# The down projection of a streaming encoder step moved behind all other matrices and cut by output columns

## The chip, the cores and the metric

The kernel runs on the 8 cores of one Trainium2 chip, each core on its own tokens. The metric is the device time in microseconds of the slowest core. TensorE (PE) multiplies, VectorE (DVE), ScalarE (ACT) and GpSimd (POOL) do the elementwise work, SyncE (SP) issues the weight loads.

## The reference, cut to what matters

```python
def trunk(x, conv_states, ...):                  # DEPTH = 1, D_MODEL = 1024, D_FF = 2816
    mo, c_new, v_rows = mixer(rmsnorm(x, norm_mix[l]), ...)   # w_in, w_s, conv, w_pa, w_pb, w_o
    x = x + mo
    x = x + swiglu(rmsnorm(x, norm_ffn[l]), w_gate[l], w_up[l], w_down[l])
    return rmsnorm(x, norm_final), ...

def swiglu(x, w_gate, w_up, w_down):
    return (jax.nn.silu(x @ w_gate) * (x @ w_up)) @ w_down

def rmsnorm(x, g):
    xf = x.astype(jnp.float32)
    r = lax.rsqrt(jnp.mean(xf * xf, axis=-1, keepdims=True) + EPS)
    return (xf * r).astype(x.dtype) * g
```

All inputs are float32: 512 prompt rows and 32 sample rows, 72 rows of their own on each core.

## The kernel before

Every core streams all weights once, as 73 slabs of 1 MB (`ORDER`, numbers 0 to 72; 128 partitions by 2048 columns, `SLAB`). SP issues the loads in slab order (L302) into a ring of 6 raw slots (`RAW`); the load of slab n waits until DVE is done with slab n-6 (L299). Float32 products are made of three passes: ACT casts a slab to its high part (`w_hi`, L521), DVE subtracts to get the low part (`w_lo`, L663), and PE adds the activations' high and low parts times `w_hi` (L330, L331) and the high part times `w_lo` (L335). `w_hi` and `w_lo` are rings of 4 slabs. A slab is worked on in two halves; the first two and the last three slabs (`FIRST_FINE`, `LAST_FINE`) in four pieces. A cast waits until PE has used the half 8 places before it (`half_used`).

Each engine's order is written out by hand and each engine works its queue strictly in that order. ACT and DVE make splits ahead of their other work: before DVE waits for a block of PE's, it makes `AHEAD` (3) or `AHEAD_SOON` (2) halves more than the block ends at (`high_to`, `low_to`, `block_there`).

The feed-forward part goes over six blocks of hidden columns: five of 512 and one of 256 (block 5, `FFN_LAST`). For block b, PE makes gate and up (2 slabs each; 1 each in block 5), ACT the SiLU (L543), DVE the product `hidden` (`make_h`, L850), PE turns it (`turn_h`, L384), ACT and DVE split it (`split_turn`). `down(b)`, two slabs of `w_down` with 256 rows each, runs after `up` of block b+1 and adds into `acc`, two PSUM banks of 512 columns. So the order of slabs at the end is gate 4 (62, 63), up 4 (64, 65), down 3 (66, 67), gate 5 (68), up 5 (69), down 4 (70, 71), down 5 (72). In block 5 the turn of block 4 comes ahead of gate 5, and the turn of block 5 behind the first slab of down 4. The split halves of `hidden` lie in two alternating buffers.

When PE is done, DVE adds the residual (`x2 + acc`, L863), ACT squares it with an accumulated sum (L638), takes the root (L643), DVE refines the inverse root (L686 to L688), POOL and DVE have multiplied by the final gain (L942, L868), and ACT and DVE scale one half each (L646, L874). Two DMAs store the halves.

```python
def make_h(b):
    block_there(f"up{b}", AHEAD_SOON if b == FFN_LAST else AHEAD)   # low_to(block_end(name) - 1 + ahead)
    dve.wait_ge(silu_done, b + 1)
```

Of the kernel before, what the change touches and what calls it, by code (L numbers as in the profile page):

```python
# [6 lines left out]
F32R = mybir.dt.float32r  # L7
ALU = mybir.AluOpType
# [8 lines left out]
P = 128  # L17
# [22 lines left out]
FFN_BLOCKS = -(-D_FF // W)  # L40
FFN_LAST = FFN_BLOCKS - 1


def slab_order():

    order = []

    def whole(matrix, c, width=W):
        rows = SLAB // width * P
        for r in range(0, D, rows):  # L50
            order.append([(matrix, r, rows, c, width)])

    def down(b):
        for r in range(b * W, min((b + 1) * W, D_FF), 2 * P):
            order.append([("w_down", r, 2 * P, 0, D)])
# [29 lines left out]
def in_slab(name):  # L85
# [6 lines left out]
UP = [last_slab("w_up", b * W) for b in range(FFN_BLOCKS)]  # L92
DOWN = [last_slab("w_down", row=min((b + 1) * W, D_FF) - 2 * P) for b in range(FFN_BLOCKS)]
FFN_WIDTH = [min(W, D_FF - b * W) for b in range(FFN_BLOCKS)]
WO = last_slab("w_o") - 3


# [59 lines left out]
def trunk_kernel(nc, slabs, x_t, cols, ws_t, bs_rows, ln_g, ln_b, norm_final, y_out, conv_out, v_out):  # L157
    ctx = ExitStack()
    with ctx:
# [7 lines left out]
        xt = sb("xt", [P, KD, P])  # L167
        xg_hi = sb("xg_hi", [P, KD, P], F32R)
        xg_lo = sb("xg_lo", [P, KD, P], F32R)
        x_tok = sb("x_tok", [P, D])  # L170
# [19 lines left out]
        a_hi, a_lo = (sb(f"a_{n}", [P, KD, OWN], F32R) for n in ("hi", "lo"))  # L190
        b_hi, b_lo = (sb(f"b_{n}", [P, KD, OWN], F32R) for n in ("hi", "lo"))
        m_hi, m_lo = (sb(f"m_{n}", [P, KD, OWN], F32R) for n in ("hi", "lo"))
        ident = sb("ident", [P, P])
# [10 lines left out]
        factor = sb("factor", [P, 1])  # L204
        squares = sb("squares", [OWN, 2])
        first_msq = sb("first_msq", [OWN, 1])
# [3 lines left out]
        x2_hi, x2_lo = a_hi, a_lo  # L210
        h_hi, h_lo = (t[:].rearrange("p (s k) n -> p s k n", s=2) for t in (b_hi, b_lo))
        gf = lng
# [32 lines left out]
        ga_done, gb_done, pa_taken = sem("ga_done"), sem("gb_done"), sem("pa_taken")  # L245
        m_made, x2_made, x3_made = sem("m_made"), sem("x2_made"), sem("x3_made")
        silu_done, h_made, acc_done = sem("silu_done"), sem("h_made"), sem("acc_done")
# [19 lines left out]
        def pair(t):  # L267

            n, k = int(t[-1]), KS
            if t[0] == "h":  # L270
                k = blocks_of(t)
                return h_hi[:, n % 2, 0:k, :], h_lo[:, n % 2, 0:k, :]
            hi, lo = {"a": (a_hi, a_lo), "B": (b_hi, b_lo), "m": (m_hi, m_lo)}[t[0]]
            return hi[:, n * KS:(n + 1) * KS, :], lo[:, n * KS:(n + 1) * KS, :]
# [4 lines left out]
        def half(n):  # L279
            return slice(n * W, (n + 1) * W)  # L280

        block = ctx.enter_context(nc.Block())
# [31 lines left out]
        def _(pe):  # L314
            def products(out, hi, lo, n, at, width, ks, first_k, last_k, there=None):

                size = SLAB // pieces(n)  # L320
                per = size // width
                for g in range(0, len(ks), per):
                    columns = [(k, slice(at + i * width, at + (i + 1) * width)) for i, k in enumerate(ks)][g:g + per]
                    piece = columns[0][1].start // size

                    pe.wait_ge(hi_ready, pieces_to(n - 1) + piece + 1)
                    for k, c in columns:
                        if there:
                            there(k)
                        pe.matmul(out, hi[:, k], w_hi[:, n % RING, c], start=k == first_k, stop=False)  # L330
                        pe.matmul(out, lo[:, k], w_hi[:, n % RING, c], start=False, stop=False)  # L331

                    pe.wait_ge(lo_ready, pieces_to(n - 1) + piece + 1)
                    for k, c in columns:
                        done = pe.matmul(out, hi[:, k], w_lo[:, n % RING, c], start=False, stop=k == last_k)  # L335
                    if (piece + 1) * size % (SLAB // 2) == 0:
                        done.then_inc(half_used if n < SLABS - 1 else acc_done, 1)

# [133 lines left out]

            def down(b, behind_first=None):
                pair_there(f"h{b}")
                n0 = DOWN[b] - FFN_WIDTH[b] // (2 * P) + 1
                for s in range(FFN_WIDTH[b] // (2 * P)):
                    n = n0 + s
                    for c in range(2):
                        products(acc[0:OWN, c, :], h_hi[:, b % 2], h_lo[:, b % 2], n, c * SLAB // 2, W,
                                 range(2 * s, 2 * s + 2), 0 if b == 0 else None, 1 if b == FFN_LAST else None)  # L480
                    if s == 0 and behind_first:
                        behind_first()

            for b in range(1, FFN_BLOCKS):
                if b < FFN_LAST:
                    whole(f"gate{b}", GATE[b], x2_hi, x2_lo, OWN, lambda: turn_h(b - 1))
                    whole(f"up{b}", UP[b], x2_hi, x2_lo, OWN)
                    down(b - 1)
                else:
# [21 lines left out]
        def _(act):  # L511
# [115 lines left out]
            for b in range(FFN_BLOCKS):  # L627
# [7 lines left out]
            act.activation(root[0:OWN], eps[0:OWN], ACT.Sqrt).then_inc(root_table, 1)  # L635
            for n in range(2):
                act.wait_ge(x3_made, n + 1)
                act.activation(silu[:, n, :], x2[0:OWN, half(n)], ACT.Square, accum_out=squares[:, n:n + 1]).then_inc(squared, 1)  # L638

            act.wait_ge(squared, 2)  # L640
            act.wait_ge(msq_ready, 4)
            act.wait_ge(root_table, 1)
            act.activation(root[0:OWN], squares[:, 1:2], ACT.Sqrt, bias=first_msq[:, 0:1], scale=1.0 / D).then_inc(root_ready, 1)  # L643
            act.wait_ge(y_gained, 1)
# [6 lines left out]
        def _(dve):  # L651
# [205 lines left out]
            split_turn(f"h{FFN_LAST}", AHEAD_SOON)  # L857
            low_to(2 * SLABS - 1)


            for n in range(2):
                dve.wait_ge(acc_done, n + 1)
                dve.tensor_tensor(x2[0:OWN, half(n)], x2[0:OWN, half(n)], acc[0:OWN, n, :], ALU.add).then_inc(x3_made, 1)  # L863
            dve.wait_ge(squared, 1)
            dve.tensor_scalar(first_msq[:], squares[:, 0:1], 1.0 / D, EPS, ALU.mult, ALU.add).then_inc(msq_ready, 1)
            dve.wait_ge(gf_ready, 1)
            dve.wait_ge(x3_made, 2)
            dve.tensor_tensor(y[:, half(1)], x2[0:OWN, half(1)], gf[0:OWN, half(1)], ALU.mult)  # L868
            dve.wait_ge(msq_ready, 4)
            dve.wait_ge(squared, 2)  # L870
            dve.tensor_scalar(msq_eps[0:OWN], squares[:, 1:2], 1.0 / D, first_msq[:, 0:1], ALU.mult, ALU.add)
            inverted(4, OWN).then_inc(factor_ready, 1)
            dve.wait_ge(factor_ready, 1)
            dve.tensor_scalar(y[:, half(1)], y[:, half(1)], factor[0:OWN, 0:1], None, ALU.mult).then_inc(y_made, 1)  # L874

        @block.gpsimd
        def _(pool):
# [61 lines left out]
            pool.tensor_scalar(gf[0:OWN, :], gf[0:OWN, :], -0.5, None, ALU.mult).then_inc(gf_ready, 1)  # L939
            pool.wait_ge(gf_ready, 1)  # L940
            pool.wait_ge(x3_made, 1)
            pool.tensor_tensor(y[:, half(0)], x2[0:OWN, half(0)], gf[0:OWN, half(0)], ALU.mult).then_inc(y_gained, 1)  # L942

# [99 lines left out]
```

## Time and profile before

| | us |
|---|---|
| median of three runs | 258.16 (257.94 to 259.37) |
| the profiled execution | 256.62 |
| its span on the slowest core (core 6) | 254.6 |
| spans of the eight cores | 248.7 to 254.6 |
| PE, DVE, ACT busy on core 6 | 222.8, 214.2, 178.8 |
| moved by DMA | 77.95 MB, mean 306 GB/s |

Times in the rows are microseconds from the first instruction of the core. The profiled execution's time is 2.0 us more than the span of its slowest core. PE's busy time is modelled, and matmuls overlap; the distance between their starts is the better measure of its pace.

### The profile page before, as it was taken

The page shows a single profiled execution, that of the slowest core. Times are in us where ns is not written, and L with a number is a line of the kernel's source. Part 1 is how long each engine was busy: PE and PEld are TensorE (multiplying, and loading weights), DVE is VectorE, ACT ScalarE, POOL GpSimd, SP SyncE. Part 2 cuts the span into 40 slices and gives each one's busy share as a digit, 9 for nine tenths or more (in the row PEclk, how much of TensorE's full clock was granted, in tenths as well). Part 3 has the DMA queues.
Part 4 walks back from the last instruction along what each step waited for, and adds up shares of the span by engine and source line. Part 5 has one row for each costly group of instructions (what it writes and reads, how often), then busy time and mean ns, then how long its engine had stood idle before and what let it go on. Part 6 is the DMA issues. An engine that isn't in the chain of part 4 may idle for free.

```text
span 254.6 us, 2908 instructions; the slowest of 8 cores (248.7 to 254.6 us)
## 1 busy us (share of the span) xinstructions
PE 222.8 (88%) x986; PEld 134.0 (53%) x986; DVE 214.2 (84%) x252; ACT 178.8 (70%) x226; POOL 33.9 (13%) x29
## 2 busy tenths in 40 slices
PE   1487798884999997889999997999999999999990
PEld 1274464452676654446665554566666644555850
DVE  0566886899999899779998999999888778788894
ACT  3457975976666883769763888986676675676983
POOL 5000600036050298000000000000000000000001
PEclk9999999999999999999999999999999999999999
DMA  6999999999999999999999999999999999999801
GB/s 88 304 289 326 336 319 322 345 345 333 323 311 304 335 341 319 317 341 283 290 344 342 341 338 332 348 332 336 338 340 338 337 341 324 332 341 301 316 7 46
DMA packets 12438, 77.95 MB, mean 306 GB/s; under 512 B 1708, under 2 KB 1708, under 8 KB 3720
## 3 DMA queue, kind: packets, MB, share of 16 engines
q1 hardware_dynamic: 11892, 77.22, 92.5%
q0 software_dynamic: 304, 0.36, 0.4%
q10 hardware_dynamic: 228, 0.18, 0.2%
q8 instruction: 8, 0.13, 0.2%
q14 instruction: 6, 0.05, 0.1%
HBM read 77.42 MB, written 0.34 MB: 305 GB/s over the span
## 4 chain that ended last, share of the span: by engine, by line
DMA 40%; PE 26%; DVE 22%; ACT 5%; issue 4%; SPq 1%; ACTq 0%
DMA w_raw<-in_slabs_dram 40%; DVE w_lo L663 17%; PE z L335 7%; PE z L330 7%; PE z L331 7%; ACT w_hi L521 4%; PE acc L335 1%; DVE hidden L850 1%; PE acc L330 1%; PE acc L331 1%; PE acc L420 1%; DVE a_lo L826 1%; PE turn_ps L384 1%; SPq L302 1%; DVE stats L694 0%
## 5 line engine op out<-in xcount | busy, mean ns | idle before, releaser
L663 DVE TENSOR_TENSOR w_lo<-w_raw,w_hi 128x1024 fp32r<-128x1024 f32 (+1 forms) x156 | 184.0, 1224 | 27.9 <-ACT w_hi L521 27.6
L521 ACT CAST w_hi<-w_raw 128x1024 fp32r<-128x1024 f32 (+1 forms) x156 | 146.6, 993 | 41.4 <-DMA w_raw<-in_slabs_dram 38.7
L330 PE MATMUL z<-w_hi,xg_hi 128*72 128x512 f32 (+2 forms) x112 | 46.5, 415 | 9.4 <-ACT w_hi L521 9.4
L331 PE MATMUL z<-w_hi,xg_lo 128*72 128x512 f32 (+2 forms) x112 | 45.2, 404 | 0.0
L335 PE MATMUL z<-w_lo,xg_hi 128*72 128x512 f32 (+2 forms) x112 | 37.8, 413 | 8.2 <-DVE w_lo L663 7.5
L330 PE MATMUL z<-w_hi,a_hi 128*72 128x512 f32 (+1 forms) x112 | 42.0, 380 | 0.4 <-ACT w_hi L521 0.3
L331 PE MATMUL z<-w_hi,a_lo 128*72 128x512 f32 (+1 forms) x112 | 41.7, 378 | 0.0
L335 PE MATMUL z<-w_lo,a_hi 128*72 128x512 f32 (+1 forms) x112 | 33.1, 383 | 1.5 <-DVE w_lo L663 1.4
L330 PEld LDWEIGHTS z<-w_hi,xg_hi 128*72 128x72 f32 (+2 forms) x112 | 17.4, 155 | 21.3 <-ACT w_hi L521 12.0
L335 PEld LDWEIGHTS z<-w_lo,xg_hi 128*72 128x72 f32 (+2 forms) x112 | 15.9, 154 | 23.0 <-DVE w_lo L663 16.5
L331 PEld LDWEIGHTS z<-w_hi,xg_lo 128*72 128x72 f32 (+2 forms) x112 | 17.4, 156 | 8.1
L335 PEld LDWEIGHTS z<-w_lo,a_hi 128*72 128x72 f32 x112 | 14.7, 141 | 12.6 <-DVE w_lo L663 6.3
L942 POOL TENSOR_TENSOR u<-x_tok,lng 72x512 f32<-72x512 f32 x1 | 1.3, 1270 | 146.8 <-DVE x_tok L863 146.8
L330 PEld LDWEIGHTS z<-w_hi,a_hi 128*72 128x72 f32 x112 | 15.8, 141 | 9.3 <-issue 1.3
L331 PEld LDWEIGHTS z<-w_hi,a_lo 128*72 128x72 f32 x112 | 15.9, 142 | 8.1
L330 PE MATMUL acc<-w_hi,b_hi 128*72 128x512 f32 x44 | 17.4, 396 | 0.2 <-ACT w_hi L521 0.2
L331 PE MATMUL acc<-w_hi,b_lo 128*72 128x512 f32 x44 | 17.3, 394 | 0.0
L335 PE MATMUL acc<-w_lo,b_hi 128*72 128x512 f32 x44 | 15.0, 400 | 0.3 <-DVE w_lo L663 0.2
L335 PEld LDWEIGHTS acc<-w_lo,b_hi 128*72 128x72 f32 x44 | 5.8, 141 | 5.6 <-DVE w_lo L663 2.5
L330 PEld LDWEIGHTS acc<-w_hi,b_hi 128*72 128x72 f32 x44 | 6.2, 141 | 4.6 <-issue 0.7
L331 PEld LDWEIGHTS acc<-w_hi,b_lo 128*72 128x72 f32 x44 | 6.2, 142 | 3.6
L716 DVE SCALAR_TENSOR_TENSOR xg_lo<-xt,col,xg_hi 128x128 fp32r<-128x128 f32 x8 | 2.4, 350 | 6.1 <-ACT xg_hi L573 6.1
(119 smaller groups left out, 173.4 us busy)
## 6 DMA issues: line engine op xcount, KB each, us to landing
w_raw<-in_slabs_dram SPq DMA_DIRECT2D x68, 1024.0 KB, 13.4
w_raw<-in_slabs_dram SPq DMA_DIRECT2D x8, 512.0 KB, 14.1
w_raw<-in_slabs_dram SPq DMA_DIRECT2D x4, 256.0 KB, 13.9
xt<-in_x_t_dram SPq DMA_DIRECT2D x2, 256.0 KB, 6.1
ws<-in_ws_t_dram POOLq DMA_DIRECT2D x1, 288.0 KB, 10.4
out_y_dram<-u SPq DMA_DIRECT2D x1, 144.0 KB
out_y_dram<-u ACTq DMA_DIRECT2D x1, 144.0 KB
col<-in_cols_dram ACTq DMA_DIRECT2D x1, 36.0 KB, 3.6
```

The lines of the kernel that those rows point to most:

```text
L302: sp.dma_start(w_raw[:, slot, at:at + size], slabs[n][:, at:at + size]).then_inc(loaded, 16)
L330: pe.matmul(out, hi[:, k], w_hi[:, n % RING, c], start=k == first_k, stop=False)
L331: pe.matmul(out, lo[:, k], w_hi[:, n % RING, c], start=False, stop=False)
L335: done = pe.matmul(out, hi[:, k], w_lo[:, n % RING, c], start=False, stop=k == last_k)
L384: last = pe.transpose(out[:, j, :], src[0:rows, j * P:(j + 1) * P], ident[0:rows, 0:rows])
L420: last = pe.matmul(out, ws[:, g, :], v[:, g * P:(g + 1) * P], start=True, stop=True)
L521: act.copy(w_hi[:, s % RING, at], w_raw[:, s % RAW, at]).then_inc(hi_ready, 1)
L663: dve.tensor_tensor(w_lo[:, s % RING, at], w_raw[:, s % RAW, at], fbits(w_hi[:, s % RING, at]), ALU.subtract).then_inc(lo_ready, 1)
L716: dve.scalar_tensor_tensor(xg_lo[:, k, :], xt[:, k, :], col[:, NORM_MIX + k:NORM_MIX + k + 1], fbits(xg_hi[:, k, :]), ALU.mult, ALU.subtra ...
L826: dve.scalar_tensor_tensor(x2_lo[:, k, :], turn_bank(f"x{n}")[:, j, :], col[:, NORM_FFN + k:NORM_FFN + k + 1], fbits(x2_hi[:, k, :]), ALU. ...
L850: dve.scalar_tensor_tensor(hidden[:, b % 2, 0:width], z[0:OWN, bank(f"up{b}"), 0:width], r_2[0:OWN, 0:1], silu[:, b % 2, 0:width], ALU.mul ...
L942: pool.tensor_tensor(y[:, half(0)], x2[0:OWN, half(0)], gf[0:OWN, half(0)], ALU.mult).then_inc(y_gained, 1)
```

## The change

All of `w_down` comes after all gate and up slabs, as slabs 62 to 72. It is cut by output columns: 512, then 256, then 256 (`FINAL_PARTS`), and within a part by the 22 tiles of 128 hidden rows (`KF`), so a part needs the turned `hidden` of all six blocks. The halves of all blocks are kept: they take the space of the scaled inputs and of the two mixer buffers, which are free by then (`act_hi`, `act_lo`). Gate 5 and up 5 become slabs 60 and 61. `down(b)` no longer stands between the blocks. The residual goes into PSUM by a float32 product with the identity: parts 0 and 1 behind up 0, part 2 behind the turn of block 5. ACT squares a part straight from PSUM as soon as PE has done it, with the table of the root loaded ahead; DVE multiplies parts 0 and 1 by the gain while slabs still arrive. Behind the last product only part 2 is squared, and DVE makes its output and scales part 1; ACT scales part 0 (columns 0 to 511). POOL's multiplication goes. The turn of block 5 stands behind the second `w_down` slab and is split with `AHEAD` in place of `AHEAD_SOON`. `make_h` is not touched.

```diff
+KF = D_FF // P
+FINAL_PARTS = ((0, W), (W, W // 2), (W + W // 2, W // 2))
-    down(FFN_LAST)
+    down()
-    f"h{FFN_LAST}": 2 * (UP[FFN_LAST] + 1) + 1,
+    f"h{FFN_LAST}": 2 * (DOWN + 1) + 1,
...
+            def residual(n):
+                at, out = final(n)
+                pe.matmul(out, ident[0:OWN, 0:OWN], x2[0:OWN, at], start=True, stop=False)
+            def down(n):
+                size = SLAB // pieces(n)
+                for piece in range(pieces(n)):
+                    tiles = [(k, *final(part), c) for k, part, c in units(n) if c // size == piece]
+                    pe.wait_ge(hi_ready, pieces_to(n - 1) + piece + 1)
+                    for k, _, out, c in tiles:
+                        at = slice(c, c + out.shape[1])
+                        pe.matmul(out, h_hi[:, k], w_hi[:, n % RING, at], start=False, stop=False)
+                        pe.matmul(out, h_lo[:, k], w_hi[:, n % RING, at], start=False, stop=False)
+                    pe.wait_ge(lo_ready, pieces_to(n - 1) + piece + 1)
+                    for k, _, out, c in tiles:
+                        ...
...
+            residual(0)
+            residual(1)
             for b in range(1, FFN_BLOCKS):
                 if b < FFN_LAST:
                     whole(f"gate{b}", GATE[b], x2_hi, x2_lo, OWN, lambda: turn_h(b - 1))
                     whole(f"up{b}", UP[b], x2_hi, x2_lo, OWN)
-                    down(b - 1)
                 else:
                     turn_h(b - 1)
                     bank_there(f"gate{b}")
                     part(f"gate{b}", GATE[b], x2_hi, x2_lo, OWN, range(KD), 0, FFN_WIDTH[b])
                     bank_there(f"up{b}")
                     part(f"up{b}", UP[b], x2_hi, x2_lo, OWN, range(KD), 0, FFN_WIDTH[b])
-                    down(b - 1, lambda: turn_h(FFN_LAST))
-            down(FFN_LAST)
+            pair_there(f"h{FFN_LAST - 1}")
+            for n in range(DOWN, SLABS):
+                if n == DOWN + KF // KS:
+                    pair_there(f"h{FFN_LAST}")
+                down(n)
+                if n == DOWN + 1:
+                    turn_h(FFN_LAST)
+                    residual(2)
...
-            split_turn(f"h{FFN_LAST}", AHEAD_SOON)
+            split_turn(f"h{FFN_LAST}")
+            act.activation(root[0:OWN], eps[0:OWN], ACT.Sqrt).then_inc(root_table, 1)
+            for n in range(2):
+                high_to(part_end(n) - 1 + AHEAD)
+                act.wait_ge(half_used, part_end(n))
+                ...
+                square(n)
             high_to(2 * SLABS - 1)
+            act.wait_ge(acc_done, 1)
+            square(2)
...
+            for n in range(2):
+                low_to(part_end(n) - 1 + AHEAD)
+                dve.wait_ge(squared, n + 1)
+                at, x = final(n)
+                dve.tensor_tensor(y[:, at], x, gf[0:OWN, at], ALU.mult).then_inc(y_gained, 1)
             low_to(2 * SLABS - 1)
-            for n in range(2):
-                dve.wait_ge(acc_done, n + 1)
-                dve.tensor_tensor(x2[0:OWN, half(n)], x2[0:OWN, half(n)], acc[0:OWN, n, :], ALU.add).then_inc(x3_made, 1)
...
+            at, x = final(2)
+            dve.scalar_tensor_tensor(y[:, at], x, factor[0:OWN, 0:1], gf[0:OWN, at], ALU.mult, ALU.mult)
+            at, _ = final(1)
+            dve.tensor_scalar(y[:, at], y[:, at], factor[0:OWN, 0:1], None, ALU.mult).then_inc(y_made, 1)
```

## Rows read from the trace of the kernel before

**Rows 1.** Page: busy time by engine; tenths of 40 equal slices.
```profile
PE 222.8 (88%) x986; PEld 134.0 (53%) x986; DVE 214.2 (84%) x252; ACT 178.8 (70%) x226; POOL 33.9 (13%) x29
PEclk9999999999999999999999999999999999999999
DMA  6999999999999999999999999999999999999801
```

**Rows 2.** Chain that ended last, core 6, from 200: start, duration, what.
```profile
209.82 1.06 ACT w_hi L521
...
210.90 0.03 DVE w_lo L663
...
212.04 0.74 DVE hidden L850
...
213.99 15.17 DMA w_raw<-in_slabs_dram
...
229.24 1.06 ACT w_hi L521
...
231.47 0.74 DVE hidden L850
232.21 1.14 DVE w_lo L663
...
233.40 0.69 PE acc L335 x2
234.09 0.25 PE turn_ps L384 x4
234.34 0.12 PE z L330
...
240.00 0.23 PE acc L330
...
242.79 0.13 PE turn_ps L384 x2
```

**Rows 3.** DMA, core 6, 236 to 246 in 40 slices of 0.25 us: busy tenths.
```profile
DMA  9989999899999998895432210000000000000000
```

**Rows 4.** Timeline, core 6, end: start, duration, what [idle before].
```profile
248.53 0.68 DVE L863 TENSOR_TENSOR x_tok<-x_tok,acc 72x512 f32<-72x512 f32 x1 [0.72 <-PE acc L335]
249.25 0.63 ACT L638 ACTIVATE silu<-x_tok 72x512 f32<-72x512 f32 x1 [0.68 <-DVE x_tok L863]
250.97 0.48 DVE L874 TENSOR_SCALAR u<-u,factor 72x512 f32<-72x512 f32 x1
251.03 0.72 ACT L646 ACTIVATE u<-u,factor 72x512 f32<-72x512 f32 x1 [0.73 <-DVE factor L688]
251.48 0.40 SPq L308 DMA_DIRECT2D out_y_dram<-u  x1
251.78 0.58 ACTq L648 DMA_DIRECT2D out_y_dram<-u  x1
```

**Rows 5.** Timeline, ACT, core 6: casts of slabs 59, 61, 69, SiLUs of both widths.
```profile
203.69 1.06 ACT L521 CAST w_hi<-w_raw 128x1024 fp32r<-128x1024 f32 x1 [0.71 <-DMA w_raw<-in_slabs_dram]
204.65 0.68 ACT L543 ACTIVATE silu<-z,r 72x512 f32<-72x512 f32 x1
209.82 1.05 ACT L521 CAST w_hi<-w_raw 128x1024 fp32r<-128x1024 f32 x1 [0.51 <-DMA w_raw<-in_slabs_dram]
235.35 1.05 ACT L521 CAST w_hi<-w_raw 128x1024 fp32r<-128x1024 f32 x1 [1.29 <-DMA w_raw<-in_slabs_dram]
238.84 0.47 ACT L543 ACTIVATE silu<-z,r 72x256 f32<-72x256 f32 x1
```

**Rows 6.** Timeline, PE, core 6: a long gap; the turns of blocks 0 to 2.
```profile
62.96 0.69 PE L335 MATMUL z<-w_lo,xg_hi 128*76 128x512 f32 x2 [1.71 <-DVE w_lo L663]
...
164.25 0.63 PE L335 MATMUL z<-w_lo,a_hi 128*72 128x512 f32 x2
165.43 0.47 PE L384 MATMUL turn_ps<-ident,hidden 72*128 72x72 f32 x4 [0.55 <-DVE hidden L850]
182.38 0.42 PE L384 MATMUL turn_ps<-ident,hidden 72*128 72x72 f32 x4
199.32 0.42 PE L384 MATMUL turn_ps<-ident,hidden 72*128 72x72 f32 x4
```

**Rows 7.** Line L420, float32 products: ns min/median/max, first and last start.
```profile
L420 PE MATMUL acc<-v,ws x16: 271/273/273, 72.2 to 73.8; 128*72 128x128 f32 x16
```

**Rows 8.** Stretches, cores 3, 4: PE, PEld, DVE, ACT, POOL busy, PEclk, DMA, GB/s.
```profile
96.00:99.00 3.00, 1.90 (x9) 0.79 (x7) 3.00 (x3) 0.00 (x0) 2.90 (x2) 1.00 1.04 350
99.00:101.30 2.30, 1.15 (x4) 0.53 (x5) 0.86 (x3) 1.91 (x3) 2.30 (x1) 1.00 0.96 335
101.30:104.70 3.40, 3.40 (x12) 2.07 (x11) 3.40 (x5) 2.90 (x4) 0.28 (x1) 0.50 1.03 316
...
19.60:21.60 2.00, 0.05 (x2) 0.03 (x1) 1.05 (x4) 1.12 (x2) 0.00 (x0) 1.00 0.87 274
...
23.00:26.40 3.40, 3.40 (x9) 2.60 (x10) 2.81 (x7) 3.39 (x6) 2.13 (x2) 0.50 0.99 347
```

**Rows 9.** Cores: span and mean granted clock of cores 4 and 6.
```profile
core 4: 252.8 us, clock 0.991
...
core 6: 254.6 us, clock 0.998
```

More of the change, by code:

```diff
@@ L51, in whole, with down @@
             order.append([(matrix, r, rows, c, width)])
-    def down(b):
-        for r in range(b * W, min((b + 1) * W, D_FF), 2 * P):
-            order.append([("w_down", r, 2 * P, 0, D)])
+    def down():
+        columns = [(k, c, width) for c, width in FINAL_PARTS for k in range(KF)]
+        slab, room = [], SLAB
+        for k, c, width in columns:
+            if slab and slab[-1][3:] == (c, width):
+                matrix, r, rows, _, _ = slab.pop()
+                slab.append((matrix, r, rows + P, c, width))
+            else:
+                slab.append(("w_down", k * P, P, c, width))
+            room -= width
+            if room == 0:
+                order.append(slab)
+                slab, room = [], SLAB
     for name in IN_ORDER:
@@ L92, with part_end, units @@
 UP = [last_slab("w_up", b * W) for b in range(FFN_BLOCKS)]
-DOWN = [last_slab("w_down", row=min((b + 1) * W, D_FF) - 2 * P) for b in range(FFN_BLOCKS)]
+DOWN = UP[-1] + 1
 FFN_WIDTH = [min(W, D_FF - b * W) for b in range(FFN_BLOCKS)]
 WO = last_slab("w_o") - 3
+def part_end(n):
+    columns = sum(width for _, width in FINAL_PARTS[:n + 1])
+    return 2 * DOWN + -(-columns * KF // (SLAB // 2))
+def units(n):
+    out, at = [], 0
+    for _, row, rows, c, width in ORDER[n]:
+        part = [first for first, _ in FINAL_PARTS].index(c)
+        for k in range(row // P, (row + rows) // P):
+            out.append((k, part, at))
+            at += width
+    return out
 TURN_AT = {
@@ L190, in trunk_kernel, with turned_tiles @@
         a_hi, a_lo = (sb(f"a_{n}", [P, KD, OWN], F32R) for n in ("hi", "lo"))
-        b_hi, b_lo = (sb(f"b_{n}", [P, KD, OWN], F32R) for n in ("hi", "lo"))
-        m_hi, m_lo = (sb(f"m_{n}", [P, KD, OWN], F32R) for n in ("hi", "lo"))
+        def turned_tiles(first, tiles, rows):
+            return (t[:, first:first + tiles * rows].rearrange("p (k n) -> p k n", k=tiles) for t in (act_hi, act_lo))
+        xg_hi, xg_lo = turned_tiles(0, KD, P)
+        b_hi, b_lo = turned_tiles(KD * P, KD, OWN)
+        m_hi, m_lo = turned_tiles(KD * (P + OWN), KD, OWN)
+        h_hi, h_lo = turned_tiles(0, KF, OWN)
         ident = sb("ident", [P, P])
@@ L204, in trunk_kernel @@
         factor = sb("factor", [P, 1])
-        squares = sb("squares", [OWN, 2])
+        squares = sb("squares", [OWN, 3])
         first_msq = sb("first_msq", [OWN, 1])
@@ L280, in half, with final @@
             return slice(n * W, (n + 1) * W)
+        def final(n):
+            c, width = FINAL_PARTS[n]
+            at = acc[0:OWN, n, 0:width] if n < 2 else z[0:OWN, bank(f"gate{FFN_LAST - 1}"), 0:width]
+            return slice(c, c + width), at
         block = ctx.enter_context(nc.Block())
@@ L336, in products @@
                     if (piece + 1) * size % (SLAB // 2) == 0:
-                        done.then_inc(half_used if n < SLABS - 1 else acc_done, 1)
+                        done.then_inc(half_used, 1)
+            def residual(n):
[12 more added lines that the diff above has]
+                    for k, _, out, c in tiles:
+                        at = slice(c, c + out.shape[1])
+                        done = pe.matmul(out, h_hi[:, k], w_lo[:, n % RING, at], start=False, stop=k == KF - 1)
+                    if (piece + 1) * size % (SLAB // 2) == 0:
+                        done.then_inc(half_used if (n, piece) != (SLABS - 1, pieces(n) - 1) else acc_done, 1)
             def bank_there(name):
@@ L471, in _ @@
             part("up0", WO + 7, x2_hi, x2_lo, OWN, high)
[L473 to L482, printed above, removed]
+            residual(0)
+            residual(1)
             for b in range(1, FFN_BLOCKS):
@@ L631, in _, with square @@
                 take(f"gate{b}", silu[:, b % 2, 0:FFN_WIDTH[b]], OWN, ACT.Silu, silu_done, r_2[0:OWN, 0:1])
[L632 removed]
+            split_turn(f"h{FFN_LAST}")
+            act.activation(root[0:OWN], eps[0:OWN], ACT.Sqrt).then_inc(root_table, 1)
+            def square(n):
+                at, x = final(n)
+                act.activation(silu[:, 0, 0:x.shape[1]], x, ACT.Square, scale=D ** -0.5,
+                               accum_out=squares[:, n:n + 1]).then_inc(squared, 1)
+            for n in range(2):
+                high_to(part_end(n) - 1 + AHEAD)
+                act.wait_ge(half_used, part_end(n))
+                if n == 1:
+                    act.wait_ge(squared, 1)
+                square(n)
             high_to(2 * SLABS - 1)
[L635 to L638 removed]
+            act.wait_ge(acc_done, 1)
             act.wait_ge(squared, 2)
+            square(2)
+            act.wait_ge(squared, 3)
             act.wait_ge(msq_ready, 4)
             act.wait_ge(root_table, 1)
[L643 removed]
+            act.activation(root[0:OWN], squares[:, 2:3], ACT.Sqrt, bias=first_msq[:, 0:1]).then_inc(root_ready, 1)
             act.wait_ge(y_gained, 1)
```

30 lines of the change are left out of this document (11 added, 19 removed).

## The prediction

> **What bounds the kernel now.** I read the page first. DMA is at 9 tenths or more in nearly every slice up to the last three, PE, DVE and ACT are at 88%, 84% and 70% [rows 1]. So up to the feed-forward part the time is that of the loads, and the change moves no byte: slab n still is 1 MB, and slab 61 should land when it landed before, whatever lies in it.
>
> The end is another stage. The loads of core 6 are practically over at 240.75, with stragglers to 243.6 [rows 3], yet the last product ends at 248.51, where DVE's residual starts [rows 4]. The chain of waits says why: from 233.40 on it is PE back to back, with no wait in it [rows 2]. PE therefore has a backlog, and what set it is the start of that run: PE could go on at 233.40 only when DVE, which had made `hidden` of block 4 in between, had the low half of slab 67. From there on PE's own pace decides. That pace is read from the distance of starts: 12 products of 512 columns take 240.00 to 242.79, so 2.79 us for a slab; the 48 of 256 columns in gate 5 and up 5 take 234.34 to 240.00, so 2.83 for a slab [rows 2]. From the last product to the end of the span it is 254.6 - 248.51 = 6.1 us: residual add, square, root, inverse root, scaling, store [rows 4].
>
> **The tail that the change shortens.** Residual add and its hand-over, 248.53 to 249.25: 0.72 gone. The last square covers 256 columns in place of 512; the SiLUs of these two widths, from PSUM too, take 0.47 and 0.68 [rows 5], so 0.21 gone. The root and what follows stay. On DVE one scaling (0.48) becomes a product of 256 columns from PSUM and a scaling of 256, about 0.47 + 0.25, so SP's store leaves some 0.24 later; but the store of ACT's half leaves 0.3 after SP's and its issue takes 0.18 longer [rows 4], which covers it. If that cover were gone it would cost at most 0.24. Sum for the tail: -0.92.
>
> **What is moved into the stream.** ACT's table and root, two squares (0.68 and 0.47) with their sums, DVE's two gain products (about 0.7 and 0.45) now stand between splits. They are bounded by what PE does meanwhile: each square is reached when PE still has the 3 halves (4.2 us) made ahead, and it holds ACT for under 1 us, so they cost 0 while PE is behind; if PE kept up with the loads instead, they would delay it by up to about 1 us each. They stand behind the last load's slot release, so SP is not touched. POOL's product ran beside ACT's square and gives nothing.
>
> **PE gets work, too.** The residual products are in float32. The mixer's float32 products show two instructions each, 16 in 1.6 us between first and last start, so 0.107 us apart for 128 columns [rows 7]: 0.21 us for 128 columns, 0.85 for 512, 0.43 for 256. Parts 0 and 1 (1.28) stand behind up 0; there PE waited for `hidden` of block 0, 0.55 by the row and 0.7 by the distance of starts [rows 6], which hides as much of them. Take +0.6 us on PE's arrival later. Part 2 (0.43) stands in the final run and counts in full.
>
> **Where PE stops instead.** This is the step that decides. `make_h` is untouched: DVE makes `hidden` of block 4 only when it has made three halves past up 4. Before, those were the two slabs of down 3, and PE had both of them to work on ahead of the turn. Now the next slabs are gate 5 (60) and up 5 (61), and the turn of block 4 stands ahead of gate 5. So PE must wait, right behind up 4 (slab 59), until slab 61 has landed, ACT has cast its first half, DVE has subtracted, and `hidden` is made. The rows have this very sequence on slab 61: cast at 209.82 [rows 5], low half at 210.90, `hidden` from 212.04 to 212.78 [rows 2]; then it was block 3, now it is block 4. PE would start its turn at about 212.84 (a hand-over takes some 0.05, as from 249.21 to 249.25 [rows 4]).
>
> When would PE be there? From block 0's turn PE runs at its own pace: turns lie 16.95 and 16.94 apart for six slabs [rows 6]. Now 15 slabs follow slab 44 up to slab 59: 165.43 + 0.6 + 15 x 2.79 + 4 turns of 0.25 = 208.9. (Slab 59 was cast at 203.69 [rows 5]; with some 4 us from cast to last product, loads would allow 207.7.) So PE stands idle from 208.9 to 212.84, 3.9 us. Queued behind its wait are gate 5, up 5 and all 11 slabs of `w_down`; ACT's split of block 4, and behind it the cast of slab 61's second half, wait too, until about 213.5.
>
> From 212.84: turn 0.25, gate 5 and up 5 5.66, 5.5 slabs in 512 columns 15.35, 5.5 in 256 columns 15.57, turn of block 5 0.13, residual 0.43. PE ends at 250.23, against 248.51: +1.72. No load stands in the way: slab 69 was cast at 235.35 [rows 5], and PE would take it at about 239. The load of slab 67 was issued at 213.99, as soon as DVE was done with 61, and landed 15.17 later [rows 2]; DVE now gets there some 2 us later, which still has it cast before PE wants it at about 233.4.
>
> **The clock.** In the traced run the granted clock was 1.00 (2.4 GHz) on core 6 in every slice [rows 1]. On core 3 it was 0.50 (1.2 GHz) from 101.30 to 104.70, after PE had been busy only 3.05 of 5.3 us (96.00 to 101.30), and on core 4 from 23.00 to 26.40, soon after PE had done nothing for 2.0 us [rows 8]. A stop of 3.9 us is longer than either, so I expect the clock to fall in it or right behind it. In such a stretch of 3.4 us PE does half the work, a loss of 1.7 us; less, where part of the stretch falls in the stop itself. Bounds: 0 (it does not fall) to 1.7 (the whole stretch is spent working, as on cores 3 and 4); I take 1.4, near the rows, since the fall need not wait for the end of the stop. All that follows on PE is the path, so it counts in full.
>
> The Trainium skill, TensorE: Matmul & The Clock Gate, section HAM oscillation — how this bites in real kernels, tells the same: an idle gap in PE's work gets its clock halved again, and the time lost is half of the throttled time. By that page the 3.4 us of the rows would cost 1.7, and the sum would be +2.5 in place of +2.2. The traced stretches of cores 3 and 4 agree with it.
>
> **Sum.** -0.92 + 1.72 + 1.4 = +2.2 us on core 6. The other cores show the same chain, and core 4, the next, is 1.8 us behind [rows 9]; a core whose loads come later stops PE longer, so the slowest stays the slowest. 256.62 + 2.2 = 258.8 for the profiled execution; the median of the runs is 258.16, so 260.4 there (+0.85%).
>
> **Rivals.**
> 1. The stop comes, the clock stays. For it: on core 6 the clock did not fall behind a gap of 1.71 us [rows 1, 6], and PE's arrival may be later than 208.9, which shortens the stop. Then +0.8 us: 259.0.
> 2. Not slower: the stop is covered. It decides at PE's arrival behind up 4: if that comes later than `hidden` (212.8), or slab 61 lands 4 us earlier, PE never stops. It would then be bound by the late slabs: cast of 69 at 235.35 plus 4.1 us to its last product (slab 67: 229.24 to 234.09, less 0.74 for `hidden` [rows 2, 5]), and 3 slabs of 2.83: about 247.9, so -0.6, with the tail -1.5: 256.7. Against it: PE's pace in rows 6 and the untouched lead of three halves.
> 3. Slower still: the late release of slab 61 and ACT's waits pass on to the loads, or the clock stays low for a second stretch of 3.4 us. Each 1.7 us: about +3.9: 262.1. Against it: DMA holds four slabs in flight (15.17 us from issue to landing at 3.2 a slab, the casts of 59 and 69 being 31.7 apart [rows 2, 5]), so 2 us of delay leave work queued.
>
> **How the numbers follow.** Forecast (stop and fall of the clock) 0.50; rival 1 0.27; rival 2 0.13; rival 3 0.10. About 0.5% (1.3 us) is what a measurement can tell from no change, so faster is under 256.9, slower over 259.4. Faster: 0.11 of rival 2. Slower: rival 3, 0.45 of the forecast, 0.03 of rival 1: 0.58. Within: the rest, 0.31. The range takes in rival 1 (259.0, less 0.8 for the scatter of the runs before: 258.2) up to just below rival 3: 258.0 to 262.0; left out are rival 2 and part of rival 3.
>
> **What would show it.** The turn of block 4 at about 212.8 with 3 to 4 us of PE's idle time before it, released by DVE's `hidden`; PE without a wait from there to about 250 to 252; a granted clock of 0.50 somewhere between 211 and 217 on the slow cores; behind the last product no add, and 5.2 us to the end. I would be wrong if PE's idle time ahead of that turn were under 2 us, if the clock stayed at 1.00, or if PE waited for splits in the last 11 slabs.

## The result, and the profile after

The changed kernel takes 260.28 us (median of 20 runs, 258.50 to 262.35) against 258.11 for the kernel before (20 runs, taken together with it): ratio 1.0113, 95% interval 1.0083 to 1.0143. The ratio is of the fast runs alone, without those in which one die ran at a lower clock, so it is not the quotient of the two medians: by the medians the changed kernel is slower by 2.2 us, by the ratio by 2.9 us. The profiled execution took 258.72 us (before 256.62), its slowest core is 4 with a span of 257.0 (before core 6 with 254.6).

The page of the changed kernel, the same lines as [rows 1]:

```profile
PE 223.8 (87%) x1058; PEld 143.0 (56%) x1058; DVE 213.3 (83%) x252; ACT 178.2 (69%) x228; POOL 31.2 (12%) x28
PEclk9999999999999999999999999999999985999998
DMA  6999999999999999999999999999999999999501
```

The busy shares say almost nothing. What is new is the 8 and the 5 in the row of the clock, between 206 and 218 us, where [rows 1] have nines throughout (the last 8 lies behind the last product); the loads run as before.

The chain of waits of the changed kernel, core 4, in the place that answers to the start of PE's last run in [rows 2]:

```profile
208.36 1.05 ACT w_hi L578
...
209.44 0.04 DVE w_lo L732
...
210.58 0.75 DVE hidden L919
...
211.38 0.74 PE turn_ps L443 x4
212.12 0.21 PE z L369
```

The waits of the same core from 200 us to the end (total, times, longest), the two rows of PE:

```profile
PEld turn_ps L443 <- DVE hidden L919: 4.0, 1, 4.0
PE turn_ps L443 <- DVE hidden L919: 3.6, 1, 3.6
```

The timeline of PE on this core, around that wait:

```profile
207.18 0.62 PE L374 MATMUL z<-w_lo,a_hi 128*72 128x512 f32 x2
211.38 0.74 PE L443 MATMUL turn_ps<-ident,hidden 72*128 72x72 f32 x4 [3.58 <-DVE hidden L919]
```

PE is through with up 4 at 207.80 and does nothing until DVE has made `hidden` of block 4, which DVE makes only behind three halves of slabs 60 and 61. Behind the turn there is no other wait of PE up to the end: the two rows above are its only ones. All eight cores have this stop, 1.95 to 4.23 us long.

Core 4 in stretches (PE, PEld, DVE, ACT, POOL busy, then granted clock, DMA, GB/s), which answers to [rows 8]:

```profile
204.00:207.80 3.80, 3.80 (x17) 2.06 (x15) 3.35 (x4) 2.62 (x3) 0.00 (x0) 1.00 0.95 323
207.80:210.40 2.60, 0.00 (x0) 0.00 (x0) 1.55 (x2) 1.04 (x1) 0.00 (x0) 1.00 1.03 331
210.40:213.80 3.40, 2.42 (x13) 2.43 (x14) 1.65 (x4) 1.65 (x3) 0.00 (x0) 0.50 0.99 325
213.80:217.20 3.40, 3.40 (x18) 3.40 (x17) 2.09 (x2) 0.65 (x1) 0.00 (x0) 0.50 1.04 333
217.20:220.00 2.80, 2.80 (x26) 2.80 (x25) 1.23 (x1) 2.73 (x4) 0.00 (x0) 0.99 0.96 328
```

The granted clock falls to 0.50 (1.2 GHz) near the end of the stop and stays there for 6.8 us: 18 products in 3.4 us at 0.50, 26 in 2.8 us at full clock. It fell on seven of the eight cores, for 6.8 us on cores 4 and 7 and for 3.4 us on five others. On core 3 (turn at 207.27, span 250.3 us) it did not fall; the stretch behind its turn, same columns:

```profile
207.20:214.00 6.80, 6.73 (x56) 6.46 (x57) 4.62 (x7) 5.60 (x7) 0.00 (x0) 1.00 1.02 323
```

The end of core 4, which answers to [rows 4]:

```profile
251.07 0.40 PE L394 MATMUL z<-w_lo,act_hi 128*72 128x256 f32 x2
251.51 0.38 ACT L695 ACTIVATE silu<-z 72x256 f32<-72x256 f32 x1 [4.49 <-PE z L394]
252.01 0.29 ACT L712 ACTIVATE root<-squares,first_msq 72x1 f32<-72x1 f32 x1
252.97 0.48 DVE L942 SCALAR_TENSOR_TENSOR u<-z,factor,lng 72x256 f32<-72x256 f32 x1
253.03 0.72 ACT L715 ACTIVATE u<-u,factor 72x512 f32<-72x512 f32 x1 [0.73 <-DVE factor L757]
253.37 0.34 DVE L945 TENSOR_SCALAR u<-u,factor 72x256 f32<-72x256 f32 x1
253.74 0.39 SPq L347 DMA_DIRECT2D out_y_dram<-u  x1
253.78 0.58 ACTq L717 DMA_DIRECT2D out_y_dram<-u  x1
```

The add is gone, and the square of 256 columns starts 0.04 us behind the last product. From that product to the end of the span it is 257.0 - 251.47 = 5.5 us, against 6.1 before. But the two stores, issued 0.30 apart in [rows 4], are now issued 0.04 apart, and from ACT's issue to the end it is 257.0 - 253.78 = 3.2 us, against 254.6 - 251.78 = 2.8.

### The profile page after: what moved, and what is told of

The parts are those of the page before. It is cut to its first block, busy times and chain, and to the rows that moved or that the text cites. A ratio compares the mean times of both kernels' runs of the same rounds, so it can differ in the third digit from the quotient of the medians.

```text
span 257.0 us, 3051 instructions; the slowest of 8 cores (250.3 to 257.0 us)
## 1 busy us (share of the span) xinstructions
PE 223.8 (87%) x1058; PEld 143.0 (56%) x1058; DVE 213.3 (83%) x252; ACT 178.2 (69%) x228; POOL 31.2 (12%) x28
## 4 chain that ended last, share of the span: by engine, by line
PE 39%; DMA 23%; DVE 23%; ACT 7%; issue 4%; SPq 1%; ACTq 0%
DMA w_raw<-in_slabs_dram 23%; DVE w_lo L732 19%; PE z L374 9%; PE z L369 8%; PE z L370 8%; ACT w_hi L578 5%; PE acc L390 3%; PE acc L394 3%; PE acc L389 3%; PE z L390 1%; PE z L394 1%; ACT L604 1%; PE z L389 1%; PE turn_ps L443 1%; SPq L341 1%
## 5 line engine op out<-in xcount | busy, mean ns | idle before, releaser
L369 PE MATMUL z<-w_hi,act_hi 128*72 128x512 f32 (+2 forms) x144 | 58.4, 405 | 9.8 <-ACT w_hi L578 9.4
L370 PE MATMUL z<-w_hi,act_lo 128*72 128x512 f32 (+2 forms) x144 | 57.2, 397 | 0.0
L374 PE MATMUL z<-w_lo,act_hi 128*72 128x512 f32 (+2 forms) x144 | 47.6, 407 | 8.9 <-DVE w_lo L732 8.2
L374 PEld LDWEIGHTS z<-w_lo,act_hi 128*72 128x72 f32 (+2 forms) x144 | 19.8, 149 | 28.1 <-DVE w_lo L732 19.8
L369 PEld LDWEIGHTS z<-w_hi,act_hi 128*72 128x72 f32 (+2 forms) x144 | 21.4, 149 | 24.8 <-ACT w_hi L578 13.0
L370 PEld LDWEIGHTS z<-w_hi,act_lo 128*72 128x72 f32 (+2 forms) x144 | 21.6, 150 | 10.4
L389 PE MATMUL acc<-w_hi,act_hi 128*72 128x512 f32 (+1 forms) x44 | 14.3, 341 | 0.0
L390 PE MATMUL acc<-w_hi,act_lo 128*72 128x512 f32 (+1 forms) x44 | 14.1, 338 | 0.0
L394 PE MATMUL acc<-w_lo,act_hi 128*72 128x512 f32 (+1 forms) x44 | 10.5, 338 | 0.0
L390 PEld LDWEIGHTS acc<-w_hi,act_lo 128*72 128x72 f32 x44 | 6.3, 142 | 2.0
```

What stands on the lines that cost most here:

```text
L389: pe.matmul(out, h_hi[:, k], w_hi[:, n % RING, at], start=False, stop=False)
L390: pe.matmul(out, h_lo[:, k], w_hi[:, n % RING, at], start=False, stop=False)
L394: done = pe.matmul(out, h_hi[:, k], w_lo[:, n % RING, at], start=False, stop=k == KF - 1)
```

## The experiments

Theory: the turn of block 4 stops PE, and the stop costs twice, once as itself and once through the clock. Rivals: the stop costs nothing and the time comes from the residual products or from the tail; or the clock, or the stop, is without effect. The experiments ran in three groups, each beside its own runs of the kernel before: the late turn, the lead, the fill and the residual alone on one chip, then two groups with the others on a second chip. The kernel before takes 253.9 to 254.3 us (medians) there, against 258.1 above, so ratios to the kernel before are compared and not times. 0.01 is 2.5 us.

**The stop taken away: the turn moved behind up 5.** In the changed kernel, two edits on PE (and the matching place in `TURN_AT`):

```diff
                 else:
-                    turn_h(b - 1)
                     bank_there(f"gate{b}")
...
                     part(f"up{b}", UP[b], x2_hi, x2_lo, OWN, range(KD), 0, FFN_WIDTH[b])
-            pair_there(f"h{FFN_LAST - 1}")
+                    turn_h(b - 1)
+            pair_there(f"h{FFN_LAST - 2}")
             for n in range(DOWN, SLABS):
+                if n == DOWN + FFN_LAST - 1:
+                    pair_there(f"h{FFN_LAST - 1}")
```

> The changed kernel with the turn of block 4 moved on PE from ahead of gate 5 to behind up 5, its split made due two slabs later, and the wait for that split put ahead of the fifth w_down slab, which is the first to need it. Theory (the stop at this turn and the fall of the clock in it are the whole loss): PE has under 0.6 us of idle time between up 4 and the end of the weights, the granted clock stays 1.00 from 200 us to the last product on every core, PE goes from up 4 to the end in the pace of the slabs or of the loads, and the time is 256.5 to 257.3 us, about 1 us under the kernel before and over 3 us under the changed one. Rival (products of 256 columns, the residual in PSUM, squares and gains between the splits cost it, the stop only stands ahead of work that would wait anyway): the time stays at 259.5 to 260.5 us.

Measured: 0.9931 (0.9902 to 0.9959), 253.11 us. On core 0 the turn comes without a wait, 3.9 us after `hidden` of block 4 was begun (208.66), and the clock is 1.00 from 200 us to the last product on every core:

```profile
212.51 0.41 PE L444 MATMUL turn_ps<-ident,hidden 72*128 72x72 f32 x4
```

So the whole loss, and more, hangs on where this one turn stands. The tail's gain and the new order of columns are in this kernel too, and in this comparison it is faster than both.

**The same stop made short from the other side: one half of lead for block 4 alone.**

```diff
-                block_there(f"up{b}", AHEAD_SOON if b == FFN_LAST else AHEAD)
+                block_there(f"up{b}", AHEAD_SOON if b == FFN_LAST else 1 if b == FFN_LAST - 1 else AHEAD)
```

> The changed kernel in which DVE makes one half in place of three past up 4 before it makes hidden of block 4; the turn stays ahead of gate 5. Theory: hidden follows the end of up 4 by about 0.8 us, PE stands 0.8 to 1.0 us ahead of the turn in place of 2 to 4, the clock stays 1.00, and the time is 256.5 to 257.5 us, like the kernel with the late turn, since the loads set the end. Rival (it is the landing of slab 61, not DVE's lead, that PE waits for): the stop stays at 2 to 4 us and the time at 260. Rival (work in the last slabs): 260.

Measured: 0.9960 (0.9938 to 0.9983), and the clock stays at 1.00 on all cores from 200 us to the last product. The waits of PE on core 4 from 200 to 240 are down to the row below, and the other cores have the same stop of 0.84 us:

```profile
PE turn_ps L443 <- DVE hidden L919: 0.8, 1, 0.8
```

It was the three halves of lead in `make_h`, which the change did not touch, that turned the new order into a stop.

**The clock told apart from the stop: PE kept busy in it.** Twelve products of 512 columns, made ahead of the turn's wait, whose sums nothing uses:

```diff
-                    turn_h(b - 1)
                     bank_there(f"gate{b}")
+                    for _ in range(12):
+                        pe.matmul(z[0:OWN, bank(f"gate{b}"), :], x2_hi[:, 0, :],
+                                  x2_hi[:].rearrange("p k n -> p (k n)")[:, 0:W], start=True, stop=True)
+                    turn_h(b - 1)
```

> The changed kernel with 12 more products of 512 columns on PE (2.8 us at the full clock) ahead of the wait of block 4's turn, into a bank whose content is written over next; they add nothing to the result. The stop stays, only PE is not idle in it. Theory: the turn starts when it did, 3.0 us behind the cast of slab 61 on the slow cores, the granted clock stays 1.00 there, and the time is 258.6 to 259.2 us: the fall of the clock costs 1.4 to 1.7 us of the changed kernel's 260.3, the stop itself the rest. Rival (the fall costs nothing, since PE has slack behind it): 260.3 us.

Measured: 1.0035 (1.0014 to 1.0057); the clock is 1.00 on all cores from 200 us to the last product. About a third of the loss is left. In the traced execution PE still waits for the same `hidden` on core 6 alone, 0.94 us. On the other seven cores the twelve products, 2.92 us long, reach to the end of `hidden` or beyond it, and hold the turn back by up to 1.1 us (core 1), so part of what is left is their own.

**The changed kernel beside these.** No edit.

> The changed kernel once more, as the base for the others on this chip. Theory: ratio to the kernel before about 1.005 to 1.012, by how late slab 61 lands here against PE's arrival; a stop of 2 to 4 us ahead of the turn of block 4 and a granted clock of 0.50 behind it on the cores where the stop is longest.

Measured: 1.0091 (1.0050 to 1.0132). The sign and, within the interval, the size of the first comparison (1.0113) hold on the second chip of the experiments. In its profiled execution, the fastest but one of ten, the stops are only 1.5 to 2.1 us and the clock fell on core 1 alone.

**All three against one set of runs.** The changed kernel, the kernel with the fill, and the kernel with the late turn again; no further edit.

> The changed kernel beside the next two on one chip and against the same runs of the kernel before, so that the parts of its loss can be subtracted. Theory: ratio 1.008 to 1.012.

> The changed kernel with the 12 idle products ahead of the turn's wait, again. Theory: the clock stays 1.00 on all cores from 200 us to the last product, and the ratio is 0.005 to 0.007 under that of the changed kernel (1.4 to 1.7 us), at 1.002 to 1.006. Rival (in the executions that count the clock costs nothing): the ratio of the changed kernel.

> The changed kernel with the turn of block 4 behind up 5, again. Theory: 0.004 to 0.008 under the kernel with the fill, since now the stop itself is gone, too: 0.993 to 0.998. Rival: no better than the fill, so the stop would cost nothing by itself.

Measured: 1.0104 (1.0043 to 1.0166), 1.0036 (1.0009 to 1.0062), 0.9971 (0.9940 to 1.0001). Of the 0.0133 between the changed kernel and the late turn, the fill takes away 0.0068 (1.7 us), which goes with the clock. The other 0.0065 (1.65 us) goes with the stop, but not with it alone: in this trace of the fill, too, PE goes from the twelve products to the turn without a wait on cores 3, 5, 6 and 7, and on core 6 they hold the turn back by 0.7 us. So the first is rather too small for the clock, the second rather too large for the stop. The split is loose besides: the intervals are nearly as wide as each part, and by the medians (256.15, 255.24, 253.40) it is 0.9 and 1.8 us. That both parts exist rests on the order of the three, the same as in the earlier runs (1.0091, 1.0035, 0.9931), and on the traces. Stretches of the changed kernel's core 5, same columns as above:

```profile
209.00:213.00 4.00, 3.02 (x17) 3.03 (x18) 2.35 (x4) 2.29 (x3) 0.00 (x0) 0.64 0.96 305
213.00:217.00 4.00, 4.00 (x33) 4.00 (x32) 2.10 (x3) 2.15 (x3) 0.00 (x0) 0.93 0.97 322
```

The same of the kernel with the fill, its slowest core 4, and of the late turn, its slowest core 3:

```profile
209.00:213.00 4.00, 2.89 (x18) 1.85 (x17) 2.53 (x3) 1.40 (x3) 0.00 (x0) 1.00 1.01 311
```

```profile
209.00:213.00 4.00, 4.00 (x30) 3.34 (x29) 2.58 (x3) 1.90 (x2) 0.00 (x0) 1.00 0.99 332
```

The turns of block 4 in the timeline of PE: cores 5 and 6 of the changed kernel, then core 4 with the fill.

```profile
209.98 0.63 PE L443 MATMUL turn_ps<-ident,hidden 72*128 72x72 f32 x4 [3.94 <-DVE hidden L919]
...
209.88 0.47 PE L443 MATMUL turn_ps<-ident,hidden 72*128 72x72 f32 x4 [2.87 <-DVE hidden L919]
```

```profile
208.10 2.92 PE L542 MATMUL z<-a_hi 128*72 128x512 f32 x12
212.14 0.47 PE L443 MATMUL turn_ps<-ident,hidden 72*128 72x72 f32 x4 [1.11 <-DVE hidden L922]
```

From the start of the turn to the last product it is 39.0 us on core 5 (209.98 to 248.99), where the clock was 0.50 from 210.1 to 213.6; 37.5 on core 6 (209.88 to 247.38) and 37.5 with the fill (212.14 to 249.64), where it was 1.00. A fallen clock costs this core 1.5 us. With the fill, PE does nothing of use on its core 4 from 208.10 to 212.14, 4.0 us, and yet the median is only 1.8 us above that of the late turn. Part of this the traces show. From the end of up 4 to the last product it is 40.0 to 41.4 us over the cores with the fill, and 37.3 to 39.0 with the late turn in its second run; the 39.0 is that of its slowest core, where PE waits for the splits of late slabs. So without the stop some of the time goes to waiting for loads. How much of the 4 us that is in the medians was not settled; the two traced executions are no typical ones (256.89 against a median of 255.24, and 251.79 against 253.40).

**The residual in PSUM alone, without the new order.** The kernel before, with the residual added by two identity products, squared from PSUM, and the gain on DVE:

```diff
+            for c in range(2):
+                pe.matmul(acc[0:OWN, c, :], ident[0:OWN, 0:OWN], x2[0:OWN, half(c)], start=True, stop=False)
...
-                act.wait_ge(x3_made, n + 1)
-                act.activation(silu[:, n, :], x2[0:OWN, half(n)], ACT.Square, ...)
+                act.wait_ge(acc_done, n + 1)
+                act.activation(silu[:, n, :], acc[0:OWN, n, :], ACT.Square, ...)
...
-                dve.tensor_tensor(x2[0:OWN, half(n)], x2[0:OWN, half(n)], acc[0:OWN, n, :], ALU.add).then_inc(x3_made, 1)
+            dve.tensor_tensor(y[:, half(0)], acc[0:OWN, 0, :], gf[0:OWN, half(0)], ALU.mult).then_inc(y_gained, 1)
...
+            dve.scalar_tensor_tensor(y[:, half(1)], acc[0:OWN, 1, :], factor[0:OWN, 0:1], gf[0:OWN, half(1)],
+                                     ALU.mult, ALU.mult).then_inc(y_made, 1)
```

> The kernel before with the end of the change alone: the residual goes into PSUM as two float32 products of 512 columns behind up 0, ACT squares and DVE multiplies from PSUM, DVE's add and POOL's product go; the order of w_down stays. Theory: PE's last product ends as in the kernel before, and from there to the end of the span it is 5.7 us in place of 6.1: 0.72 for the add less, and up to 0.4 more because DVE's last step (0.74 in place of 0.48 us) lets both stores run at the same time. Time 257.5 to 258.0 us. Rival (the float32 products push PE back for good): PE ends 1.7 us later and the time is 259.4 us.

Measured: 0.9957 (0.9928 to 0.9987). The products do not push the end of PE: from the cast of slab 61 to the last product it is 206.81 to 245.44, 38.6 us, as before (209.82 to 248.51, 38.7 [rows 2, 4, 5]). The end of core 6:

```profile
247.16 0.75 DVE L872 SCALAR_TENSOR_TENSOR u<-acc,factor,lng 72x512 f32<-72x512 f32 x1
247.22 0.72 ACT L648 ACTIVATE u<-u,factor 72x512 f32<-72x512 f32 x1 [0.73 <-DVE factor L690]
247.93 0.39 SPq L308 DMA_DIRECT2D out_y_dram<-u  x1
247.97 0.58 ACTq L650 DMA_DIRECT2D out_y_dram<-u  x1
```

5.7 us from the last product to the end, 0.4 less than before, and here too the two stores are issued together. This part of the change is good by itself. By the ratio it gives as much as the change with the late turn (0.9931 and 0.9971), so of the new order of `w_down` nothing can be told that it adds.

**The residual products earlier, the store split, and both,** each on top of the late turn. First, parts 0 and 1 between the high and the low products of up 0's first slab, where PE waited:

```diff
-            part("up0", WO + 5, x2_hi, x2_lo, OWN, low)
+            part("up0", WO + 5, x2_hi, x2_lo, OWN, low, middle=(lambda: residual(0), lambda: residual(1)))
...
-            residual(0)
-            residual(1)
```

> The kernel with the late turn, and in it the float32 residual products of parts 0 and 1 moved from behind up 0 to where PE waits for low halves in the first slab of up 0 (0.92 and 0.33 us of idle time in the kernel with the late turn). Theory (PE's pace alone bounds that kernel from block 0's turn to its end): the turn of block 0 follows its hidden at once and the time is 0.5 to 0.7 us under the kernel with the late turn, ratio to the kernel before 0.990 to 0.992. Rival (the loads bound it): no change, 0.993 to 0.995.

Measured: 0.9961 (0.9934 to 0.9987). The turn of block 0 does come 0.6 us earlier behind its `hidden` (core 4: 162.55 to 163.34; late turn alone 162.56 to 163.93), and the time does not move: 0.6 us is missing before the end. On core 0 PE meets `hidden` of block 3 again (197.69, its turn at 198.49). With the late turn PE is close to the loads; on the slowest core 3 of the second such run, PE's waits from 163 to the end are for splits:

```profile
PE acc L390 <- ACT w_hi L581: 0.4, 1, 0.4
PE acc L395 <- DVE w_lo L735: 0.3, 1, 0.3
```

Then, DVE scales part 1 first and SP stores parts 1 and 2 one by one:

```diff
+            for n in range(2):
+                c, width = FINAL_PARTS[n + 1]
+                sp.wait_ge(y_made, n + 1)
+                sp.dma_start(y_out[:, c:c + width], y[:, c:c + width]).then_inc(y_stored, 16)
...
-            at, x = final(2)
-            dve.scalar_tensor_tensor(y[:, at], x, factor[0:OWN, 0:1], gf[0:OWN, at], ALU.mult, ALU.mult)
             at, _ = final(1)
             dve.wait_ge(y_gained, 2)
             dve.tensor_scalar(...).then_inc(y_made, 1)
+            at, x = final(2)
+            dve.scalar_tensor_tensor(...).then_inc(y_made, 1)
```

> The kernel with the late turn, in which DVE scales part 1 ahead of part 2 and SP stores each by itself, so the first 72 KB leave 0.4 us earlier. Theory (two stores that run at the same time slow each other, which costs 0.35 us of the tail): from PE's last product to the end of the span 5.2 to 5.3 us in place of 5.5. Rival (a third store costs as much as its start gains): 5.5 us or more.

Measured: 0.9963 (0.9933 to 0.9993). The tail does not become shorter: 5.4 to 5.5 us on the even cores, 5.85 to 5.9 on the odd ones. On core 3 (last product to 241.57, span 247.5):

```profile
243.44 0.82 SPq L350 DMA_DIRECT2D out_y_dram<-u  x2
243.88 0.56 ACTq L722 DMA_DIRECT2D out_y_dram<-u  x1
```

Both edits together:

> The late turn, the early residual and the split store together. Theory: the sum of both, 0.8 to 1.0 us under the kernel with the late turn, ratio to the kernel before about 0.989. Rival: no better than the kernel with the early residual.

Measured: 0.9970 (0.9936 to 1.0004). Nothing is added.

**Why the tail fell short: one store moved away from the other.** The late turn without DVE's last product, so that SP's store leaves earlier; output columns 768 to 1023 are not made in this kernel.

```diff
-            at, x = final(2)
-            dve.scalar_tensor_tensor(y[:, at], x, factor[0:OWN, 0:1], gf[0:OWN, at], ALU.mult, ALU.mult)
```

> The kernel with the late turn without DVE's last product, so columns 768 to 1023 of the output are left unmade; SP's store leaves some 0.4 us earlier, ahead of ACT's. Theory (stores that run at the same time slow each other): from PE's last product to the end of the span 5.1 to 5.2 us in place of 5.5. Rival (the last store alone sets the end): 5.5 us.

One execution, 253.12 us. The end of core 4 in the first run of the late turn (span 250.5), then in this kernel (span 250.4):

```profile
246.57 0.72 ACT L718 ACTIVATE u<-u,factor 72x512 f32<-72x512 f32 x1 [0.73 <-DVE factor L760]
247.28 0.39 SPq L348 DMA_DIRECT2D out_y_dram<-u  x1
247.33 0.58 ACTq L720 DMA_DIRECT2D out_y_dram<-u  x1
```

```profile
246.84 0.35 DVE L946 TENSOR_SCALAR u<-u,factor 72x256 f32<-72x256 f32 x1
246.90 0.72 ACT L718 ACTIVATE u<-u,factor 72x512 f32<-72x512 f32 x1 [0.72 <-DVE factor L760]
247.22 0.40 SPq L348 DMA_DIRECT2D out_y_dram<-u  x1
247.65 0.58 ACTq L720 DMA_DIRECT2D out_y_dram<-u  x1
```

ACT scales the same half, behind the same root, and issues the same store. From that issue to the end it is 3.2 us where SP's store is issued 0.05 before it, and 2.7 where it is issued 0.43 before it. The tails are 5.0 to 5.3 us over the cores, 5.03 on core 4, against 5.48 there with the late turn. By these figures alone SP's store could set the end, since from its issue to the end it is 3.1 to 3.2 us in both. The DMA packets in the two traces tell otherwise: ACT's store is the last to finish in both. Side by side SP's packets run from 248.11 to 249.53 and ACT's from 248.37 to 249.70, so 1.4 and 1.3 us; apart they run from 248.04 to 248.94 and from 248.66 to 249.57, 0.9 us each. The stores slow each other. The Trainium skill, DMA: Bandwidth & Descriptors, section Issuing engines are not separate DMA queues, tells why this can be: DMAs started by different engines run on the same 16 DMA engines and interleave. The two traces agree, with 0.4 us.

## Why the prediction was right, and where it was not

The total was right (260.4 against 260.28, 258.8 against 258.72 in the profiled execution). That is partly luck: three terms were off and cancel. On the slowest core the turn came at 211.38 and not 212.84 (-1.46), from there to PE's end it took 40.1 and not 37.4 + 1.4 (+1.3), and the tail took 5.5 and not 5.2 (+0.3).

**The stop: right.** It stands where it was put, is released by DVE's `hidden` as said, and lasts 3.58 us on the slowest core and 3.74 on core 6, against 3.9 (1.95 to 4.23 over all cores). Moving the turn alone, or shortening the lead alone, takes the loss away; this is shown, not only argued. The turn itself came 1.46 earlier on the slowest core because slab 61 was cast at 208.36 there and at 209.82 on core 6 before [rows 5]. On core 4 itself it had been cast at 208.10, so the change delayed it little; the prediction had taken the loads of one core in one trace for those of the slowest core. PE's pace up to the stop was right, 42.83 us from the turn of block 0 (164.97) to the end of up 4 (207.80) against 42.85; but it came 1.1 us earlier than the 208.9 of the prediction, and so the length of the stop came out although both its ends were off.

**PE's pace behind the stop: right.** The prediction's 37.4 us from the turn of block 4 to the last product are 37.5 on core 3 of the changed kernel (207.27 to 244.76), the core whose clock did not fall, and PE has no wait in between.

**The clock: right that it falls, its size too small on the slowest core.** One stretch of 3.4 us costs 39.0 - 37.5 = 1.5 us (cores 0, 2, 6: 39.0, 38.8, 38.9), as the 1.4 taken. But the step said that 1.7 is the upper bound, and on core 4 two stretches followed each other, 40.1 - 37.5 = 2.6. That case stood as half of rival 3, with 0.10 between them. The rule cited in the prediction from the Trainium skill, TensorE: Matmul & The Clock Gate, section HAM oscillation — how this bites in real kernels, half of the throttled time, gives 1.7 and 3.4 as an estimate; the measured 1.5 and 2.6 are below it, and on core 4 the first 0.98 us of the stretch lies in the stop (210.40 to 211.38), where a low clock costs nothing. That is not the whole of it: on core 0 the stretch lies behind the turn from start to end (212.9 to 216.3, turn at 211.40), and it cost 1.5 us there, too.

**"The slowest stays the slowest": wrong.** Core 4 took the place of core 6, and it is one of the two cores with the long fall of the clock. The reason given, that later loads make a longer stop, does not hold either: core 2 has the latest turn (211.96) with a stop of 3.02 us, core 7 the longest stop (4.23) with its turn at 210.66.

**The tail: its cover was mis-sized.** The add and half of the square went as expected. The step that failed is that SP's later store is covered by ACT's, "if that cover were gone it would cost at most 0.24". The cover was counted in issue times, and these came as counted; but the two stores share what carries them. From ACT's issue to the end it is 3.2 in place of 2.8 us, so the tail gained 0.6 and not 0.92. The packets of the two stores take 1.4 and 1.3 us on core 4, against 0.9 each on core 6 before, and the run with the stores apart has the 0.9 again.

**The residual products: right.** +0.6 us was taken for their arrival, and the turn of block 0 stands 0.6 us later behind its `hidden` with them than with them moved away. In the prediction's sum this only shortened the stop. That it would show in the time of the late-turn kernel was expected of that run, and was not so: taking it out gave nothing measurable. That the loads hold that kernel fits PE's waits for splits there, but was not tried by itself.

**Rivals.** The stop without the clock (rival 1, +0.8 on before) is about what the fill makes of it: 1.0035 and 1.0036, +0.9 us, with the length of the twelve products in it. The covered stop (rival 2, 0.6% faster) is what the late turn makes of it: 0.9931 and 0.9971, a gain of 0.7 to 1.8 us. Both prices roughly held, though neither is what the change as it stands does in the median. The late turn beats both kernels in the first of its two comparisons; in the second the interval reaches 1.0001.

## What to carry to other kernels

When work is moved away from between two steps, ask which wait it was covering: here `down(3)` had hidden the time that DVE's lead of three halves costs, and a lead written for one order became a stop in the next. Where the clock fell behind the stop of 2 to 4 us on TensorE, that cost another 1.5 us, and 2.4 to 2.6 where it stayed low for a second stretch. Moving one turn behind two slabs, or one smaller number in the lead, took more than the whole loss away. Of a shorter tail, look at the last transfers themselves: time saved ahead of two stores that then leave together is partly given back.

## What the runs showed that was not expected

The clock stayed at 0.50 for a second stretch of 3.4 us on cores 4 and 7, with PE busy 2.42 us of the first on core 4; on five others one stretch was all. Stops of 1.95 and 1.98 us (cores 1 and 3) ended differently, with a fall on core 1 and none on core 3; core 6 of the later run stood still for 2.87 us without one. So a length of the stop alone did not decide it here. A third store made the tail of the odd cores 0.4 us longer than that of the even ones; why the two kinds of core differ was not tried.
